# Which groups of expert rows VectorE adds and which TensorE adds, in a PEER layer fed by gathers

**Trace summary.** One profiled execution on the slowest core, in us unless ns is written; L12 is line 12 of the kernel. 1 busy time (PEld: TensorE's weight loads), 2 busy tenths in 40 slices (PEclk: granted clock), 3 DMA queues, 4 the chain that ended last, 5 costly groups with the idle time before them and its releaser, 6 DMA issues.

```text
span 3373.1 us, 34493 instructions
## 1 busy us (share of the span) xinstructions
PE 2744.0 (81%) x9728; PEld 1688.4 (50%) x9728; DVE 2323.2 (69%) x5049; ACT 812.3 (24%) x2728; POOL 1134.2 (34%) x1028
## 2 busy tenths in 40 slices
PE   8988579989887678999888768998988877666666
PEld 7876235666655234666655324576665422222222
DVE  2226786776688686767578777677578879667665
ACT  2000223412122222521222222432122222222222
POOL 0000433333333343333233433333323344444442
PEclk9999789999988889999998889999988889887778
DMA  4343899999999999999999989999999899999997
GB/s 163 117 146 113 372 375 377 417 375 427 421 362 362 406 363 357 420 394 406 425 387 359 397 355 352 420 420 375 426 399 368 355 406 381 425 402 406 424 427 333
DMA packets 169696, 1232.51 MB, mean 365 GB/s; under 512 B 18833, under 2 KB 18961, under 8 KB 20113
## 3 DMA queue, kind: packets, MB, share of 16 engines
q0 software_dynamic: 147456, 1073.81, 77.6%
q1 hardware_dynamic: 20880, 152.13, 11.3%
q10 hardware_dynamic: 1152, 4.19, 0.3%
HBM read 1225.87 MB, written 4.19 MB: 365 GB/s over the span
## 4 chain that ended last, share of the span: by engine, by line
PE 34%; DVE 28%; DMA 19%; issue 15%; POOL 2%; ACT 1%; DVEq 1%; POOLq 0%; ACTq 0%; SPq 0%
DMA rows<-rows_dram,expert 19%; PE ps L684 13%; PE ps L541 9%; DVE rows L1045 8%; PE ps L646 3%; DVE total L1057 3%; PE ps L536 3%; DVE vr L728 2%; PE ps L633 2%; POOL rows L351 2%; DVE maskedT L731 1%; PE ps L554 1%; DVE pick8k L940 1%; DVE pick8k L935 1%; DVE ret L942 1%
## 5 line engine op out<-in xcount | busy, mean ns | idle before, releaser
L684 PE MATMUL ps<-rows,diag 128*128 128x512 f32 x3200 | 1593.4, 652 | 440.1 <-ACT diag L465 439.8
L351 POOL DMA_INDIRECT rows<-rows_dram,expert x1024 | 1134.0, 1107 | 2205.5 <-PE ps L684 823.6
L1045 DVE CUSTOM_DVE_ANT_0 rows<-rows,x 128x1024 f32<-128x1024 f32 x1024 | 1229.3, 1225 | 641.6 <-DMA rows<-rows_dram,expert 609.6
L684 PEld LDWEIGHTS ps<-rows,diag 128*128 128x128 f32 x3200 | 651.5, 210 | 1295.4 <-issue 746.4
L541 PE MATMUL ps<-xT,weights 128*128 128x256 f32 x2688 | 598.5, 381 | 4.5 <-DVE ret L847 3.6
L541 PEld LDWEIGHTS ps<-xT,weights 128*128 128x128 f32 x2688 | 512.5, 191 | 102.0 <-issue 35.1
L452 ACT ACTIVATE hact<-hdot 128x2 f32<-128x2 f32 x512 | 103.8, 203 | 1886.8 <-DVE hdot L1045 1886.1
L465 ACT ACTIVATE diag<-const,hact 128x128 f32<-128x128 f32 x800 | 277.6, 394 | 108.7 <-PE ps L684 74.7
L1057 DVE SCALAR_TENSOR_TENSOR total<-rows,hact,total 128x1024 f32<-128x1024 f32 x224 | 287.4, 1283 | 4.0
L455 ACT ACTIVATE hact<-hact,gate 128x1 f32<-128x1 f32 x1024 | 245.6, 286 | 16.8
L646 PE MATMUL ps<-weights,merged 128*128 128x128 f32 x1024 | 124.4, 286 | 18.9 <-DVE merged L871 18.9
(11 more groups left out here) (137 smaller groups left out, 1464.4 us busy)
## 6 DMA issues: line engine op xcount, KB each, us to landing
weights<-weights_dram SPq DMA_DIRECT2D x132, 1024.0 KB, 8.7
rows<-rows_dram,expert POOLq DMA_INDIRECT x1024, 10.5
xT<-xT_dram SPq DMA_DIRECT2D x4, 1024.0 KB, 6.7
x1n<-xn_dram SPq DMA_DIRECT2D x4, 1024.0 KB, 13.2
out_dram<-x ACTq DMA_DIRECT2D x8, 512.0 KB, 8.2
par<-par_dram SPq DMA_DIRECT2D x1, 2308.0 KB, 18.9
kept_weights<-weights_dram SPq DMA_DIRECT2D x2, 1024.0 KB, 8.5
const<-const_dram SPq DMA_DIRECT2D x1, 714.0 KB, 8.2
```

The source lines that it names most:

```text
L351: pool.indirect_dma_start(out=rows[:, buf].rearrange("p a d -> p (a d)"), out_offset=None, in_=rows_d, in_offset=bass.IndirectOffsetOnAxis ...
L684: last = pe.matmul(acc[:, t, n * 512:n * 512 + 512], diag[:, ON_TENSOR.index(g) % 2, i, :], rows[:, buf, 1, n * 512:n * 512 + 512], start= ...
L1045: ins = dve.tensor_tensor_reduce(rows[:, buf, 0, :], rows[:, buf, 0, :], x1[:, t, :], 1.0, 0.0, ALU.mult, ALU.add, hdot[:, g % DEPTH, i:i ...
```

**Old kernel.**

- time, median of 3: 3376.13 us (3374.89 to 3381.53)
- profiled execution: 3374.89 us, span 3373.1 us
- TensorE busy: 2744.0 us (81%)
- VectorE busy: 2323.2 us (69%)
- ScalarE busy: 812.3 us (24%)
- GpSimd busy: 1134.2 us (34%)
- mean granted clock of TensorE: 0.911 of 2.4 GHz
- read from HBM: 1225.87 MB, 365 GB/s over the span

**Computes.**

```python
def peer(x, w_query, sub_keys, expert_down, expert_up):
    q = (xt @ w_query).reshape(T, PEER_HEADS, 2, PEER_HALF_DIM)
    half_scores = jnp.einsum("thpd,pnd->thpn", q, sub_keys)
    half_vals, half_idx = lax.top_k(half_scores, PEER_TOPK)
    ...
    top_scores, top_pos = lax.top_k(cand_scores, PEER_TOPK)
    experts = jnp.take_along_axis(cand_idx, top_pos, axis=-1)
    gates = jax.nn.softmax(top_scores, axis=-1)
    ...
        down = jnp.take(expert_down, eb, axis=0)
        up = jnp.take(expert_up, eb, axis=0)
        act = jax.nn.gelu(jnp.einsum("phkd,pd->phk", down, xb), approximate=False)
        return jnp.einsum("phk,phkd->pd", gb * act, up)
```

**Change tried.** ON_VECTOR was made of every third group from g = 36 on, up to g = 116: 36, 39, ..., 63 in the first tile (10 groups) and 65, 68, ..., 116 in the second (18), 28 of 128. It becomes every fourth group from g = 1 to g = 125, 16 in each tile, 32 of 128. All others are summed by TensorE. Since both tiles now have equally many, TOTAL_STEPS is one number, and `on_vector` uses it as such.

```diff
--- before.py
+++ after.py
@@ -40,12 +40,14 @@
 GROUPS = TILES * SLOTS // PAIR
 TGROUPS = SLOTS // PAIR
 DEPTH = 4
-
+TOTAL_STEPS = 1 + PAIR * (TGROUPS // 4)
 
 
 _ROUNDS = -(-GROUPS // (RING // PAIR))
 _SHORT = _ROUNDS * (RING // PAIR) - GROUPS
 PLACE = [j for r in range(_ROUNDS) for j in range(RING // PAIR - ((r + 1) * _SHORT // _ROUNDS > r * _SHORT // _ROUNDS))]
+ON_VECTOR = [g for g in range(GROUPS) if g % 4 == 1]
+ON_TENSOR = [g for g in range(GROUPS) if g % 4 != 1]
 VECTOR_LAG = 2
 WRING = 2
 KEPT = 2
@@ -73,9 +75,6 @@
 TAIL_END = TAIL_AT[-1] + 1
 AHEAD = 3
 MIX_END = GROUPS - 7
-ON_VECTOR = [*range(TAIL_END + 4, TGROUPS, 3), *range(TGROUPS + 1, MIX_END - 1, 3)][:-1]
-ON_TENSOR = [g for g in range(GROUPS) if g not in ON_VECTOR]
-TOTAL_STEPS = [1 + PAIR * sum(g // TGROUPS == t for g in ON_VECTOR) for t in range(TILES)]
 
 _EFFORT = dict.fromkeys(("kv", "qa", "qr", "kr", "vr", "gr", "gate", "out", "query"), 5) | dict.fromkeys(
     ("branch", "ret_out", "norm"), 3) | dict.fromkeys(("scores", "halves", "pick"), 2)
@@ -273,7 +272,7 @@
         def on_vector(b, g):
 
             t = g // TGROUPS
-            return at(b, TOTAL_STEPS[t], 1 + PAIR * sum(n // TGROUPS == t and n <= g for n in ON_VECTOR))
+            return at(b, TOTAL_STEPS, 1 + PAIR * sum(n // TGROUPS == t and n <= g for n in ON_VECTOR))
 
         def used_before(b, g):
```

**Predicted.** It took VectorE to bound the second tile's rankings, TensorE 1350 to 1500 us, the gathers the last block. 3376 + 72 (rankings) - 8 (mixers) = 3440 us; it predicted 3438, 3400 to 3475 in 8 of 10 cases.

**After the run.** New time over old: 1.0172, so slower.

The changed kernel takes 3434.47 us, median of 4 runs (3433.31 to 3438.53), against 3375.98 us before: ratio 1.0172, 95% interval 1.0154 to 1.0190. It is 58 us slower. The profiled execution has a span of 3429.7 us, 56.6 us more than before.

The account below looks back on a forecast made before the run.

Parts of the forecast that it names:

- VectorE has no slack in the ranking stretch: Second tile's rankings, 1163 to 1280 us: VectorE bounds, busy 100.01 of 117 us, largest idle group 5.2 us, none on gathered rows.
- Seven pairs of additions cost 18 us a block, 72 us in all: Among the rankings: seven added groups of 2.57 us each, 18 us a block, four times, 72 us.
- Taking groups from TensorE frees nothing there: Ranking stretch: giving TensorE's groups to VectorE saves no time, as TensorE is busy 80.93 of 117 us.
- the groups 117, 121 and 125: Block end, already busy: these groups on VectorE put 5 us back.
- The mixer stretches give back 8 us: Stretches overlapping the next block's mixer, three mixers: between -10 and +10 us in all, taken as -8.
- The relief: 1700 to 1880 us, VectorE busy 153.80 of 180: fewer groups on VectorE give back perhaps 8 us.
- a cost of 5 us: 1350 to 1500 us, TensorE at its limit: the three groups of the first tile cost perhaps 5 us.
- The count of moved groups: Stretches overlapping the next block's mixer: VectorE loses five groups, 12.8 us a block, and TensorE gains five.
- The last block hides its share behind the gathers: Last block, 2920 to 3350 us: runs at the gathers' pace, 417 GB/s, and hides its share.
- The sum: Whole kernel: 3376 + 72 - 8 = 3440 us; the prediction given is 3438 us.
- The other side, in which the stretch absorbs the additions: Ranking stretch's 17 idle us absorb the additions, relief counts fully, three times 12.8 us: 3338 us; faster given 0.05.
- TensorE's clock: Second rival, after the result: loss from TensorE's granted clock, 0.88 to 0.80, groups 5 to 33, second block; no chance given.

**Why the prediction came out right, and where its steps missed.**

The forecast was 3438 us, slower; the changed kernel took 3434.47 us. The main cause of the loss is VectorE's own time for the additions of groups 5 to 29, in the stretch where VectorE also ranks the second tile's scores. Fourteen idle additions a block, whose result nobody uses, put into that stretch alone, with nothing moved and no buffer waiting for them, cost 55 us (ratio 1.0170, 1.0153 to 1.0187); keeping the same buffers longer with no work added cost nothing (0.9999, 0.9990 to 1.0009). The changed kernel with the eight groups 1, 5, ..., 29 given back to TensorE took 3387 us, and the kernel before with only these eight moved to VectorE 3420 us, against 3380 us.

The time from the first dot of one group to that of the next, groups 0 to 32 of the second block, shows it directly (us, from the traces; `idle adds` is the kernel before with the idle additions):

```
group        0   1   2   3    4    5   6   7    8   9   10  11   12  13   14  15  16
before       5.0 4.9 4.9 7.7  10.9 13.5 2.3 9.7  2.3 6.9 2.3 9.7  2.4 9.7  2.3 6.9 2.3
after        7.0 5.8 4.9 10.2 10.3 9.7  2.3 12.2 2.3 6.9 2.3 12.2 2.3 10.1 2.3 9.4 2.3
idle adds    5.4 4.9 4.9 7.9  10.3 13.6 2.3 12.4 2.3 6.9 2.3 12.5 2.3 10.1 2.3 9.6 2.3
group        17  18  19   20  21  22  23   24  25  26  27  28  29  30  31  32
before       9.7 2.4 9.7  2.3 6.9 2.3 9.7  2.4 9.7 2.3 6.9 2.3 2.7 6.5 7.3 6.3
after        9.7 2.3 12.2 2.3 6.9 2.3 12.2 2.3 9.7 2.3 9.4 2.3 2.7 3.1 7.2 5.4
idle adds    9.7 2.3 12.5 2.3 6.9 2.3 12.4 2.3 9.7 2.3 9.6 2.3 2.7 5.4 8.2 4.9
```

Every addition pair (at groups 7, 11, 15, 19, 23, 27) lengthens its group by 2.5 to 2.8 us, its own time; that at 31 does not.

Point by point:

- **VectorE has no slack in the ranking stretch.** Right. It was read from VectorE busy 100 of 117 us with no wait for gathered rows, while ScalarE waited for it. One group of the changed kernel, in order of time, has the additions between the last dot and the next ranking, with no gap to hide in:

```profile
1191.57 1.22 DVE L1044 CUSTOM_DVE_ANT_0 rows<-rows,x 128x1024 f32<-128x1024 f32 x1
1192.72 0.08 DVE L1044 DVE_READ_ACCUMULATOR2_ANT hdot<- 128x1 f32 x1
1192.72 2.60 DVE L1056 SCALAR_TENSOR_TENSOR total<-rows,hact,total 128x1024 f32<-128x1024 f32 x2
1195.24 0.29 DVE L723 MAX8 maskedT<-merged 128x8 f32<-128x128 f32 x1
```

  Over the whole span TensorE leads by busy time, 81% to VectorE's 69%, and would have named the wrong engine. The Trainium skill, "Perfetto Trace Analysis", section "Optimization Strategy" under "Identifying Performance Opportunities", says that a kernel can have several regimes with another most-contended engine in each. This trace agrees: VectorE was busy 100.01 of 117 us among the rankings, TensorE 148.69 of 150 us from 1350 to 1500 us.

- **Seven pairs of additions cost 18 us a block, 72 us in all.** The mechanism was right, the size too large: groups 5 to 33 grew by 42.4 us. The idle additions alone grew them by 59.3 us. Six pairs of 2.5 us, four times, are 60 us: the seventh, at group 31, falls after the last ranking, where VectorE waits for rows anyway (10.5 us of such waits in the second block before, 3.5 after). The rest, 17 us, is what the next two points gave back, 9.8 and 7.5 us.

- **Taking groups from TensorE frees nothing there.** This step failed, though not among the rankings themselves but right behind them. With TensorE's sum of the eight groups 1, 5, ..., 29 left out, and ScalarE's diagonals for it, and done by nobody, the kernel took 3366.12 us, 13.8 us less than before (0.9966, 0.9954 to 0.9977). In the second block no group from 5 to 28 changed by more than 0.1 us. The forecast had read TensorE busy 80.93 of 117 us up to 1280 us, and stopped there. In the 43 us behind, groups 29 and up, the next block's first mixer parts run as well: TensorE was busy throughout, GpSimd waited 34.4 us for its sums before it could refill buffers, and VectorE 10.5 us for rows. The kernel before, from 1282 us on, first all engines, then GpSimd's and VectorE's waits:

```profile
1282.00:1325.00 43.00, 43.00 (x163) 28.56 (x162) 28.83 (x63) 11.60 (x36) 11.14 (x11) 0.98 0.85 321
```

```profile
POOL rows L351 <- PE ps L684: 34.4, 6, 8.3
```

```profile
DVE rows L1045 <- DMA rows<-rows_dram,expert: 10.5, 5, 2.9
```

  Leaving the groups out shortened groups 5 to 33 by 4 us in each of the three blocks with a next mixer, and not in the last (+2.0 us); in sum 9.8 us. That, with the stall of the next point, is why the changed kernel lost 17 us there in the last block and 7 us in each of the two in the middle. That it is TensorE's relief and not ScalarE's is argued: ScalarE was busy 11.60 of these 43 us.

- **A stall of 3.7 us went away.** The forecast didn't have it. At group 5 of the two middle blocks VectorE stood still between a dot and the read of its sum, released by nothing that the profile shows; in the changed kernel this is gone, as group 5 in the series shows (13.5 to 9.7 us). The kernel before, at the start of a block's loop:

```profile
1162.35 1.23 DVE L1045 CUSTOM_DVE_ANT_0 rows<-rows,x 128x1024 f32<-128x1024 f32 x1 [5.24 <-issue]
1167.28 0.08 DVE L1045 DVE_READ_ACCUMULATOR2_ANT hdot<- 128x1 f32 x1 [3.70 <-issue]
```

  The two stalls, 3.70 and 3.78 us, are 7.5 us together. They were also there with the idle additions, and gone in the two kernels that have the early additions, the changed one and the one with only these moved. The stall makes most of the difference between +8.5 us (idle additions) and +4.0 us (the change) for groups 5 to 17 of the second block. What makes it come and go stays open.

- **Group 1 was counted and not priced, and the starts of blocks were left out.** This term was missing: groups 0 to 5 grew by 4.8, 4.6 and 4.7 us in the last three blocks. Of each, 2.1 to 2.6 us come with the early groups (the kernel before with only these moved had +2.1, +2.1, +2.6): group 1's additions, 2.5 us at group 3 in the series. About 2 us come with the late ones (+1.9, +1.9, +2.3 with the early groups given back). There the gathers set the pace (423 GB/s before), and the trace shows the held buffers of group 125: the next gather waited 7.1 us for VectorE's addition, and VectorE then 4.53 us for rows:

```profile
1141.14 1.14 POOL L350 DMA_INDIRECT rows<-rows_dram,expert  x1 [7.12 <-DVE total L1056]
```

```profile
1147.21 1.23 DVE L1044 CUSTOM_DVE_ANT_0 rows<-rows,x 128x1024 f32<-128x1024 f32 x1 [4.53 <-DMA rows<-rows_dram,expert]
```

  This second part is read from the traces and wasn't isolated by a run of its own. It costs at the start of the next block, not at the end of this one: there the forecast had put 5 us for the groups 117, 121 and 125, and groups 112 to 128 became 2 to 5 us shorter in the first three blocks.

- **The mixer stretches give back 8 us.** The working of this step failed, though its range of -10 to +10 us holds the sum. The relief had been read from 1700 to 1880 us, groups 94 to 120 of the second block, in which VectorE was busy 153.80 of 180 us. These groups took 4.1, 3.5 and 2.0 us longer in the first three blocks, and not less. The loss is clearest in groups 80 to 112: +7.4, +7.4 and +7.2 us, and +4.6, +8.3 and +8.4 us with only the groups from 33 on placed as in the changed kernel. In the four runs that kept these groups as in the kernel before, the three blocks together changed by -1.3 to +1.0 us. The views have groups 80 to 112 of the second block, before and after, all engines and then GpSimd's waits:

```profile
1612.70:1825.20 212.50, 176.75 (x755) 124.69 (x754) 155.87 (x327) 43.34 (x154) 72.25 (x66) 0.92 0.96 392
1634.50:1854.40 219.90, 191.73 (x808) 132.91 (x807) 150.73 (x324) 45.11 (x160) 72.52 (x68) 0.95 0.95 390
```

```profile
POOL rows L351 <- DVE total L1057: 88.6, 9, 14.4
POOL rows L351 <- PE ps L684: 48.4, 9, 9.2
```

```profile
POOL rows L350 <- PE ps L683: 91.1, 17, 16.2
POOL rows L350 <- DVE total L1056: 39.2, 5, 10.1
```

  VectorE did 5 us less and TensorE 15 us more, and GpSimd waited 43 us more for TensorE's sums and 49 us less for VectorE's. That TensorE's added work is the reason is read from this and wasn't isolated. Against it stand the block's end, where VectorE was busy 41.5 of 45.4 us in groups 112 to 120 and one pair of additions less made the stretch 2.5 us shorter in each of the three blocks, and groups 64 to 80, 1.4 to 2.7 us shorter, which is no more than they vary. In groups 33 to 64, where the forecast had a cost of 5 us, nothing clear of their variation showed. All of groups 33 to 128 changed by +1.4 us in sum. By the medians the new placement from group 33 on costs 7 us alone (ratio 1.0022, 1.0012 to 1.0032), about what the starts of blocks lose in its profile (6 us). The count of moved groups was off too: up to group 121 the first tile gave back two and the second three, and the forecast then priced 117 and 121 again at the block's end.

- **The last block hides its share behind the gathers.** Right behind its rankings: from group 33 on it took 3.7 us less, at 421 GB/s.

- **The sum.** 42.4 + 13.2 + 1.4 = 57.0 us, against the forecast 72 - 8 = 64. That the two are near is in part luck, as the misses had opposite signs: 30 us too much among the rankings, 13 us not priced at the starts, and 9 us in the mixers, where +23 us in groups 80 to 112 met -22 us before and behind them.

- **The other side, in which the stretch absorbs the additions.** It did so only with the last pair of each block. The reason given, idle time spread in tiny gaps, held but for one gap of 3.70 us at the stretch's start, before the first ranking; the wait of 5.2 us that the forecast read as the largest ended at 1162.35 us and so lies before the stretch.

- **TensorE's clock** is not the cause. Between groups 5 and 33 of the second block the granted clock, a mean over the levels 1.2 and 2.4 GHz, fell from 0.88 to 0.80 as TensorE's busy time fell from 122.93 of 160 to 108.39 of 167 us; with the idle additions it was 0.86 and these groups took 15 us more; with TensorE's sums of the eight groups left out it was 0.84 and they took 4 us less. That activity is what releases the clock stands in the Trainium skill, "TensorE: Matmul & The Clock Gate", section "What's actually happening"; the trace agrees.

**What to carry to other kernels.**

Price moved work at the place where it lands, at full length where that engine is the pace and at nothing where it waits, and look at both ends of the stretch apart: here six of seven pairs cost their full 2.5 us and the seventh nothing. Do the same with the engine that is relieved; TensorE, busy 81 of 117 us in one stretch, was busy 43 of 43 us right behind it, and there its relief counted. A sum over a long stretch can hide a loss and a gain: here +1.4 us over groups 33 to 128 held +23 us in 80 to 112. A ring buffer held longer cost nothing among the rankings; at the starts of blocks, where the gathers set the pace, the traces put some 2 us a block on it, which no run isolates.

**What the runs showed of the hardware.**

VectorE stood still for 3.7 us at the start of the loop of a block, between a dot and the read of its accumulator, in the kernel before and in four of the runs (3.4 to 3.8 us there), and not in the two kernels that have the early additions; beside it stood a pause of 4.4 to 5.2 us before the first dot, which did not go away. Additions put at other groups of the program were enough for the stall to go, and it was worth 7.5 us in two blocks. No run isolates the cause.
